# A hybrid block on one core: squares added up by VectorE, the last norm's roots behind the up projection, a ring of four in the down projection

## The chip, the cores and the metric

The kernel runs on one core of a Trainium2 chip. TensorE (PE) multiplies, VectorE (DVE) and ScalarE (ACT) work elementwise, GpSimd (POOL) helps in the attention, and SyncE (SP) issues the DMA transfers. Each engine works through its own program in order, and semaphores couple the programs. The metric is device time in microseconds (us).

## The reference

One sequence of 1024 tokens with width 1024 passes two hybrid attention layers, then one mixer layer with a feed-forward part, then a last norm:

```python
def rms_norm(x, g):
    return x * rsqrt(mean(x * x, -1) + 1e-6) * g

for i in range(2):                      # hybrid_layer
    mod = silu(c) @ ada_w[i] + ada_b[i]
    shift, scale, gate = split(mod, 3)
    h = rms_norm(x, norm_g[i]) * (1 + scale) + shift
    ...                                 # three kinds of attention, gated
    x = x + gate * (concat(o_mla, o_na, o_d) @ w_out[i])
h = rms_norm(x, attn_norm)
...                                     # gated linear attention, S5, RG-LRU
x = x + concat(mixers) @ w_out2
h = rms_norm(x, mlp_norm)
up, gv = split(h @ w_up, 2)             # 2816 columns each
up = causal_dwconv(up, conv_w, conv_b)  # three taps along the tokens
x = x + (gelu(up) * gv) @ w_down
out = rms_norm(x, final_norm)
```

## The kernel before, in words

Activations lie transposed: 128 features on the partitions, 1024 tokens along a row, so `x` is eight tiles of 128x1024. A float32 product is made of three products of a shorter format (`fp32r`): each operand is parted into a high part (`w_hi`, `h_hi`, a copy by ScalarE) and a low part (`w_lo`, `h_lo`, a subtraction by VectorE), and `mm3_wide` multiplies hi x hi, hi x lo and lo x hi. A tile of 128 output features over 1024 inputs is 48 products of 512 columns. Weight tiles come through two places of `w_raw`: `sp_tile` loads, `act_tile` and `dve_tile` part, `pe_tile` multiplies, and the load of a tile waits for the parting of the tile two before it.

**A norm.** `act_square` squares a tile of `x`, and `pe_sum` multiplies the squares by a matrix of 1/1024 in plain float32 (`sq,mean_d`), so that the mean of squares of each token stands on all partitions, in banks 6 and 7. `act_root` takes the logarithm and the exponential for the inverse root, `dve_root` refines it with one Newton step of three operations, and `dve_normed` and `act_normed` scale `x` and part it into `h`. This happens at four places: before layer 0, before layer 1, before the mixers (the number n is 0, 1 and 2) and before the feed-forward part (n is 3). For n = 1, 2 and 3 the sums stand among the tiles of the output projection ahead of them: tile t is multiplied, then the squares of tile t - 1 are summed.

**The output projections.** `pe_out1` (layers 0 and 1) and `pe_out2` (the mixers) multiply eight tiles; VectorE adds each to the residual, which SP has loaded before, and SP stores the sum to `x_all`. In layer 0 VectorE also computes the next layer's modulation among the tiles (`dve_mod`: eight operations a tile; `pe_mod` sums them on TensorE), and behind tile 1 its rope tables. In layer 1 VectorE prepares the parameters of S5, ending with `bb`, which TensorE transposes in two parts (`pe_s5_turn`, behind tile 6 and behind tile 7) and ScalarE evicts into `bt`.

**The way up.** 44 tiles alternate between `up` and `gv`. ScalarE evicts an `up` tile, VectorE makes the convolution of it (three operations on 1024 tokens), ScalarE applies Gelu, and VectorE multiplies by the `gv` tile straight from PSUM into `gg`.

**The way down.** For each half of the 1024 output features, 22 steps k: `act_down` and `dve_down` part 128 rows of `w_down` and one tile of `gg` into `wd3` and `gg3`, which have two places each, and TensorE adds products for four output tiles (`PART`, m) in four pairs of banks. With the last k of a half, `dve_add_down` adds the residual, `act_square_down` squares, and `dve_total` adds the squares up; one product at the end (`total,mean_d`) gives the last norm's mean.

## Time and profile before

| | us |
|---|---|
| median of 3 runs (3275.72 to 3284.5) | 3279.44 |
| the profiled execution | 3277.48 |
| its span in the profile | 3275.7 |
| TensorE busy | 3045.4 |
| VectorE busy | 1737.6 |
| ScalarE busy | 1160.0 |
| GpSimd busy | 388.0 |

The span is the time between the first and the last instruction; the rest of the execution lies around it. A busy TensorE is not one at its peak, since its clock has two levels and the ends of pipelined products are modelled; the view by stretches gives the granted clock (`PEclk`, 1.00 is full, 0.50 half). In the timeline each row has its start, its duration (of a run of equal instructions from first start to last end), the engine, the line, the operation with its tiles and their count; in brackets stand the idle time of the engine ahead of it and what ended that.

### The profile page before, as it was taken

Reading aid. Unit: us, or ns where it says so; the run is one execution under the profiler, and the core shown is the slowest. Engines: PE = TensorE matmul, PEld = TensorE weight load, DVE = VectorE, ACT = ScalarE, POOL = GpSimd, SP = SyncE. Lnnn points to the kernel's source line nnn. Section 1 sums busy time; section 2 is a strip of 40 time slices with the busy share of each in tenths; the row PEclk is TensorE's granted clock in tenths of the full one; section 3 lists DMA queues with packets and bytes.
Section 4 is the critical chain, followed back from the end, with each engine's and each line's share of the span. In section 5 each row is a group of like instructions: output and inputs, shape, how many; then the busy total and the mean of one; then the engine's idle time right before and its main releaser. Section 6 shows DMA issues by size and latency. Waiting matters only on the chain.

```text
span 3275.7 us, 40066 instructions
## 1 busy us (share of the span) xinstructions
PE 3045.4 (93%) x16688; PEld 2503.2 (76%) x16688; DVE 1737.6 (53%) x2567; ACT 1160.0 (35%) x2027; POOL 388.0 (12%) x330
## 2 busy tenths in 40 slices
PE   5999999899998999998999997999788999999996
PEld 3998877787776988877787775776566888887885
DVE  8124367767665133577767536998544323333344
ACT  2222466663313122557653313134322111212232
POOL 0042023421000160024410000000000000000000
PEclk8999999899999999998999998999699999999998
DMA  5111100000242111100000121010032111112112
GB/s 230 47 45 49 51 30 1 1 1 14 99 160 74 51 45 39 51 21 1 1 14 15 69 77 46 31 49 16 1 109 71 45 52 52 45 48 81 49 45 74
DMA packets 50852, 163.91 MB, mean 50 GB/s; under 512 B 8416, under 2 KB 12016, under 8 KB 48624
## 3 DMA queue, kind: packets, MB, share of 16 engines
q1 hardware_dynamic: 50672, 161.36, 14.0%
q8 instruction: 131, 2.15, 0.2%
q14 instruction: 49, 0.40, 0.0%
HBM read 144.56 MB, written 16.78 MB: 49 GB/s over the span
## 4 chain that ended last, share of the span: by engine, by line
PE 77%; DVE 11%; ACT 9%; issue 2%; DMA 2%; POOL 0%; SPq 0%; DVEq 0%; ACTq 0%; POOLq 0%
PE ps L360 71%; PE ps L375 5%; ACT e L378 3%; DVE at_nm L945 3%; ACT pt L378 1%; DVE acc_mod L387 1%; DMA wa<-ada 1%; DVE pt L1035 1%; ACT stk L378 1%; DVE x L387 0%; DVE stk L387 0%; DVE na_s L938 0%; ACT na_k L378 0%; DVE na_q L387 0%; DVE na_kl L387 0%
## 5 line engine op out<-in xcount | busy, mean ns | idle before, releaser
L378 ACT ACTIVATE w_hi<-w_raw 128x1024 fp32r<-128x1024 f32 (+3 forms) x155 | 150.5, 971 | 840.3 <-PE ps L360 815.0
L381 DVE TENSOR_TENSOR w_lo<-w_raw,w_hi 128x1024 fp32r<-128x1024 f32 (+3 forms) x155 | 176.5, 1139 | 435.1 <-ACT w_hi L378 434.8
L360 PE MATMUL ps<-h_hi,w_hi 128*128 128x512 f32 x1040 | 329.7, 399 | 45.5 <-DVE h_lo L381 22.7
L360 PE MATMUL ps<-w_hi,h_hi 128*128 128x512 f32 (+3 forms) x1024 | 356.5, 348 | 2.5 <-ACT lat_sq L378 1.7
L378 ACT ACTIVATE e<-ps,at_nm 128x1024 f32<-128x1024 f32 x224 | 249.5, 1114 | 302.4 <-DVE at_nm L945 277.8
L360 PE MATMUL ps<-w_lo,h_hi 128*128 128x512 f32 (+3 forms) x1024 | 353.7, 345 | 0.0
L360 PE MATMUL ps<-w_hi,h_lo 128*128 128x512 f32 (+3 forms) x1024 | 353.5, 345 | 0.0
L945 DVE TENSOR_REDUCE at_nm<-ps 128x1 f32<-128x1024 f32 x224 | 268.1, 1215 | 108.5 <-PE ps L360 107.3
L360 PE MATMUL ps<-h_lo,w_hi 128*128 128x512 f32 x1040 | 323.6, 393 | 0.0
L360 PE MATMUL ps<-h_hi,w_lo 128*128 128x512 f32 x1040 | 323.3, 392 | 0.0
L360 PE MATMUL ps<-stk,stk 96*128 96x512 f32 x832 | 260.3, 432 | 24.7 <-ACT stk L378 14.2
L360 PEld LDWEIGHTS ps<-h_hi,w_hi 128*128 128x128 f32 x1040 | 197.2, 190 | 95.2 <-issue 49.6
L360 PEld LDWEIGHTS ps<-h_lo,w_hi 128*128 128x128 f32 x1040 | 197.6, 190 | 41.9
L360 PEld LDWEIGHTS ps<-h_hi,w_lo 128*128 128x128 f32 x1040 | 197.2, 190 | 41.7
L360 PEld LDWEIGHTS ps<-w_hi,h_hi 128*128 128x128 f32 x1024 | 194.3, 190 | 22.6 <-issue 3.3
L360 PEld LDWEIGHTS ps<-w_lo,h_hi 128*128 128x128 f32 x1024 | 194.4, 190 | 16.4 <-issue 1.0
L360 PEld LDWEIGHTS ps<-w_hi,h_lo 128*128 128x128 f32 x1024 | 194.2, 190 | 15.3
L375 PE MATMUL ps<-ident,e 128*128 128x128 f32 x1280 | 176.8, 283 | 17.1 <-DVE e L387 13.7
L375 PEld LDWEIGHTS ps<-ident,e 128*128 128x128 f32 x1280 | 152.9, 147 | 50.5 <-ACT pt L378 25.0
L360 PEld LDWEIGHTS ps<-stk,stk 96*128 96x128 f32 x832 | 144.4, 195 | 59.2 <-ACT stk L378 15.3
L360 PE MATMUL ps<-g_hi,w_hi 128*128 128x512 f32 x384 | 127.2, 413 | 8.8 <-DVE g_lo L381 8.1
L360 PEld LDWEIGHTS ps<-v_diff,pt 128*128 128x128 f32 x1024 | 126.0, 200 | 2.8 <-DVE ot L1090 0.4
(355 smaller groups left out, 5163.1 us busy)
## 6 DMA issues: line engine op xcount, KB each, us to landing
wa<-ada SPq DMA_DIRECT2D x16, 1536.0 KB, 7.2
w_raw<-w_up SPq DMA_DIRECT2D x44, 512.0 KB, 3.4
w_raw<-w_out SPq DMA_DIRECT2D x24, 512.0 KB, 4.3
x_all<-x SPq DMA_DIRECT2D x24, 512.0 KB, 2.9
wd<-w_down SPq DMA_DIRECT2D x44, 256.0 KB, 2.5
na_bias<-na_bias SPq DMA_DIRECT2D x12, 768.0 KB, 4.1
x<-xT SPq DMA_DIRECT2D x16, 512.0 KB, 7.2
w_raw<-w_g SPq DMA_DIRECT2D x16, 512.0 KB, 3.4
```

The lines of the kernel that those rows point to most:

```text
L360: return pe.e.matmul(out, lhsT, rhs, start=start, stop=stop)
L375: return pe.e.transpose(out, in_, ident[:, :])
L378: return act.e.activation(out, in_, func, **kw)
L381: return dve.e.tensor_tensor(out, a, b, op)
L387: return dve.e.scalar_tensor_tensor(out, a, s1, b, op0, op1)
L945: dve.e.tensor_reduce(nm[:, half, q, m:m + 1], wide(2 * m if kind == "diff" else b), AX.X, ALU.max, negate=True).then_inc(*maxed.done(l, i ...
L1035: dve.e.tensor_copy(out, wide(4)[:, 0:out.shape[-1]]).then_inc(*p_dve.done(l, i))
```

## The change

For n = 1, 2 and 3, VectorE adds the first seven tiles of squares up (`dve_total`, six additions, into the place of the roots), and TensorE multiplies by the matrix only twice, behind the last tile (`pe_sums`). For n = 3 the norm is taken apart: `x` times the gain, without the roots, is parted into `h3` while the output projection runs (`act_up_input`, `dve_up_input`); `pe_sums(3)` stands behind the first tile of the way up, and VectorE multiplies each `up` tile by the roots as it evicts it and Gelu's result by the roots ahead of the product with `gv`. ScalarE no longer evicts `up`. The weights of the first two up tiles are parted in the loop of the output projection. On the way down, `wd3` and `gg3` have four places (`RING`); the loaded `wd` keeps two. The last four steps of each half are multiplied output tile by output tile: four steps for m = 0, then for m = 1, and so on. Tiles have moved in memory, with new waits for the stores of the residual.

```diff
@@ -294,14 +297,17 @@
-        gg = sb("gg", 6.25, [P, FT, S])
-        up = [sb(f"up{j}", 94.25 + 4.125 * j, [P, S + FFN_CONV - 1]) for j in range(2)]
-        cv = [sb(f"cv{j}", 102.5 + 4 * j, [P, S]) for j in range(2)]
+        h3 = [sb(n, kb, [P, DT, S], F32R) for n, kb in (("h3_hi", 6.25), ("h3_lo", 78.5))]
+        sq3, r3 = sb("sq3", 38.25, [P, 2, S]), sb("r3", 115, [P, S])
+        gg_parts = [sb("gg0", H0, [P, 16, S]), sb("gg1", 38.25, [P, FT - 16, S])]
+        gg = [gg_parts[t // 16][:, t % 16, :] for t in range(FT)]
+        up = [sb(f"up{j}", kb, [P, S + FFN_CONV - 1]) for j, kb in enumerate((74.375, 62.25))]
+        cv = [sb(f"cv{j}", 66.375 + 4 * j, [P, S]) for j in range(2)]
         cw, wd = sb("cw", 110.5, [P, FT, 4]), sb("wd", 111, [P, 2, HALF])
-        xl = sb("xl", H0, [P, DT, S])
-        wd3 = [sb(n, kb, [P, 2, HALF], F32R) for n, kb in (("wd_hi", H0 + 32), ("wd_lo", H0 + 36))]
-        gg3 = [sb(n, kb, [P, 2, S], F32R) for n, kb in (("gg_hi", H0 + 40), ("gg_lo", H0 + 48))]
-        dsq, total, dr = sb("dsq", H0 + 56, [P, 2, S]), sb("total", W0, [P, S]), sb("dr", W0 + 4, [P, S])
+        xl = sb("xl", 6.25, [P, DT, S])
+        wd3 = [sb(n, kb, [P, RING, HALF], F32R) for n, kb in (("wd_hi", W0 + 8), ("wd_lo", W0 + 16))]
+        gg3 = [sb(n, kb, [P, RING, S], F32R) for n, kb in (("gg_hi", 78.5), ("gg_lo", 94.5))]
+        dsq, total, dr = sb("dsq", 62.25, [P, 2, S]), sb("total", W0, [P, S]), sb("dr", W0 + 4, [P, S])
@@ -537,14 +543,20 @@
+        def squares(n):
+            return sq3 if n == 3 else sq
+
+        def roots(n):
+            return r3 if n == 3 else r
+
         def act_square(n, t):
...
-                act.wait_ge(*summed.by(n, t - 2))
-            fn(sq[:, t % 2, :], x[:, t, :], ACT.Square).then_inc(*squared.done(n, t))
+                act.wait_ge(*(totaled.by(n, max(t - 2, 1)) if n else summed.by(n, t - 2)))
+            fn(squares(n)[:, t % 2, :], x[:, t, :], ACT.Square).then_inc(*squared.done(n, t))
@@ -553,13 +565,31 @@
+        def dve_total(n, t):
+
+            if t:
+                dve.wait_ge(*squared.by(n, t))
+                if t > 1:
+                    dve.wait_ge(*totaled.by(n, t - 1))
+                sums, of = roots(n)[:, :], squares(n)
+                tt(sums, of[:, 0, :] if t == 1 else sums, of[:, t % 2, :], ALU.add).then_inc(*totaled.done(n, t))
+
+        def pe_sums(n):
+
+            claim_wide(6)
+            pe.wait_ge(*totaled.by(n, DT - 2))
+            mm_wide(6, full, mean_d[:, :], roots(n)[:, :], True, False)
+            pe.wait_ge(*squared.by(n, DT - 1))
+            mm_wide(6, full, mean_d[:, :], squares(n)[:, (DT - 1) % 2, :], False, True).then_inc(*summed.done(n, DT - 1))
+            free_wide(6, newtoned.by(n, "n1"))
+
         def act_root(n):
             act.wait_ge(*summed.by(n, DT - 1))
-            rsqrt(r[:, :], wide(6), rooted, n).then_inc(*rooted.done(n, "r"))
+            rsqrt(roots(n)[:, :], wide(6), rooted, n).then_inc(*rooted.done(n, "r"))
         def dve_root(n):
             dve.wait_ge(*rooted.by(n, "r"))
-            newton(r[:, :], sq[:, 0, :], wide(6), newtoned, n).then_inc(*newtoned.done(n, "r"))
+            newton(roots(n)[:, :], squares(n)[:, 0, :], wide(6), newtoned, n).then_inc(*newtoned.done(n, "r"))
@@ -1540,13 +1570,11 @@
-                if t:
-                    pe_sum(l + 1, t - 1)
...
-            pe_sum(l + 1, DT - 1)
+            pe_sums(l + 1)
@@ -1572,6 +1600,8 @@
+                if t:
+                    dve_total(l + 1, t - 1)
@@ -2413,39 +2443,46 @@
-                if t + 2 < DT:
-                    sp_tile(out2_tile(t + 2))
+                sp_tile(out2_tile(t + 2))
...
-            sp_tile(out2_tile(DT))
-            sp_tile(out2_tile(DT + 1))
...
         def pe_out2():
...
-                if t:
-                    pe_sum(3, t - 1)
-            pe_sum(3, DT - 1)
         def act_out2():
             act_mixed(OUT2_K[6:])
-            for t in range(DT):
-                if t + 1 < DT:
-                    act_tile(out2_tile(t + 1))
+            for t in range(DT + 1):
+                act_tile(out2_tile(t + 1))
...
-            act_square(3, DT - 1)
+                    act_up_input(t - 1)
...
+        def act_up_input(t):
+            fn(h3[0][:, t, :], x[:, t, :], ACT.Copy, scale=v2("mlp_norm", neg2)[:, t:t + 1]).then_inc(*h_hi_done.done(3, t))
+
+        def dve_up_input(t):
+            dve.wait_ge(*h_hi_done.by(3, t))
+            stt(h3[1][:, t, :], x[:, t, :], v2("mlp_norm", neg2)[:, t:t + 1], h3[0][:, t, :].bitcast(F32), ALU.mult,
+                ALU.subtract).then_inc(*h_done.done(3, t))
         def dve_out2():
             dve_mixed(OUT2_K[3:])
-            for t in range(DT):
-                if t + 1 < DT:
-                    dve_tile(out2_tile(t + 1))
-                dve.wait_ge(*x_in[t].by("res", 2))
-                dve.wait_ge(*projected.by(out2_tile(t)))
-                tt(x[:, t, :], wide(2 * (t % 2)), x[:, t, :], ALU.add).then_inc(*added.done(2, t))
+            for t in range(DT + 1):
+                if 0 < t < DT:
+                    dve_total(3, t - 1)
+                if t:
+                    dve.wait_ge(*added.by(2, t - 1))
+                    dve_up_input(t - 1)
+                dve_tile(out2_tile(t + 1))
+                if t < DT:
+                    dve.wait_ge(*x_in[t].by("res", 2))
+                    dve.wait_ge(*projected.by(out2_tile(t)))
+                    tt(x[:, t, :], wide(2 * (t % 2)), x[:, t, :], ALU.add).then_inc(*added.done(2, t))
@@ -2458,7 +2495,9 @@
         def pool_up():
-            pool.wait_ge(*g_parted.by(2, DT - 1))
+            pool.wait_ge(*h_done.by(3, DT - 1))
+            for t in (4, 6, 7):
+                pool.wait_ge(*x_out[t].by(3))
@@ -2466,21 +2505,17 @@
         def pe_up():
...
-                pe_tile(T, 2 * (j % 4), h, range(DT), (lambda k: h_done.by(3, k)) if j == 0 else None)
-                free_wide(2 * (j % 4), evicted.by(T) if j % 2 == 0 else ffn_dve.by("gg", j // 2))
+                pe_tile(T, 2 * (j % 4), h3, range(DT), (lambda k: h_done.by(3, k)) if j == 0 else None)
+                free_wide(2 * (j % 4), ffn_dve.by("gg" if j % 2 else "up", j // 2))
+                if j == 0:
+                    pe_sums(3)
         def act_up():
...
-                if j + 1 < N_UP:
+                if 0 < j < N_UP - 1:
                     act_tile(T + 1)
-                if kind == "up":
-                    if t >= 2:
-                        act.wait_ge(*ffn_dve.by("conv", t - 2, 2))
-                    else:
-                        act.wait_ge(*gla_set.by("up", t))
-                    evict_to(T, 2 * (j % 4), up[t % 2][:, FFN_CONV - 1:], ACT.Copy).then_inc(*evicted.done(T))
-                else:
+                if kind == "gv":
@@ -2488,19 +2523,28 @@
-                if j + 1 < N_UP:
+                if 0 < j < N_UP - 1:
...
-                    dve.wait_ge(*evicted.by(T))
+                    if t < 2:
+                        dve.wait_ge(*gla_set.by("up", t))
+                    if t == 0:
+                        for n in range(DT):
+                            dve.wait_ge(*x_out[n].by(3))
+                    dve.wait_ge(*projected.by(T))
+                    tt(a[:, FFN_CONV - 1:], wide(2 * (j % 4)), r3[:, :], ALU.mult).then_inc(*ffn_dve.done("up", t))
+                    dve.wait_ge(*ffn_dve.by("up", t))
...
+                    dve.wait_ge(*ffn_act.by("gelu", t))
+                    tt(c, c, r3[:, :], ALU.mult).then_inc(*ffn_dve.done("rooted", t))
+                    dve.wait_ge(*ffn_dve.by("rooted", t))
                     dve.wait_ge(*projected.by(T))
-                    dve.wait_ge(*ffn_act.by("gelu", t))
-                    tt(gg[:, t, :], wide(2 * (j % 4)), c, ALU.mult).then_inc(*ffn_dve.done("gg", t))
+                    tt(gg[t], wide(2 * (j % 4)), c, ALU.mult).then_inc(*ffn_dve.done("gg", t))
@@ -2529,32 +2573,41 @@
-            if i >= 2:
-                act.wait_ge(*down_pe.by(i - 2, PART - 1))
+            if i >= RING:
+                act.wait_ge(*down_pe.by(i - RING, PART - 1))
...
-            fn(wd3[0][:, i % 2, :], wd[:, i % 2, :], ACT.Copy).then_inc(*down_act.done("wd", i))
-            fn(gg3[0][:, i % 2, :], gg[:, k, :], ACT.Copy).then_inc(*down_act.done("gg", i))
+            fn(wd3[0][:, i % RING, :], wd[:, i % 2, :], ACT.Copy).then_inc(*down_act.done("wd", i))
+            fn(gg3[0][:, i % RING, :], gg[k], ACT.Copy).then_inc(*down_act.done("gg", i))
         def dve_down(i):
...
-            tt(wd3[1][:, i % 2, :], wd[:, i % 2, :], wd3[0][:, i % 2, :].bitcast(F32), ALU.subtract).then_inc(
+            tt(wd3[1][:, i % RING, :], wd[:, i % 2, :], wd3[0][:, i % RING, :].bitcast(F32), ALU.subtract).then_inc(
...
-            tt(gg3[1][:, i % 2, :], gg[:, k, :], gg3[0][:, i % 2, :].bitcast(F32), ALU.subtract).then_inc(
+            tt(gg3[1][:, i % RING, :], gg[k], gg3[0][:, i % RING, :].bitcast(F32), ALU.subtract).then_inc(
...
         def pe_down():
             for i, (o, k) in enumerate(DOWN):
-                pe.wait_ge(*down_dve.by("gg", i))
-                for m in range(PART):
-                    if k == 0:
-                        claim_wide(2 * m)
-                    mm3_wide(2 * m, [a[:, i % 2, m * P:(m + 1) * P] for a in wd3], [a[:, i % 2, :] for a in gg3], k == 0,
-                             k == FT - 1).then_inc(*down_pe.done(i, m))
-                    if k == FT - 1:
+                if k < FT - RING:
+                    pe.wait_ge(*down_dve.by("gg", i))
+                    for m in range(PART):
+                        pe_down_product(i, m)
+                elif k == FT - RING:
+                    for m in range(PART):
+                        for n in range(i, i + RING):
+                            pe.wait_ge(*down_dve.by("gg", n))
+                            pe_down_product(n, m)
...
+        def pe_down_product(i, m):
+            k = DOWN[i][1]
+            if k == 0:
+                claim_wide(2 * m)
+            mm3_wide(2 * m, [a[:, i % RING, m * P:(m + 1) * P] for a in wd3], [a[:, i % RING, :] for a in gg3], k == 0,
+                     k == FT - 1).then_inc(*down_pe.done(i, m))
@@ -2680,8 +2733,6 @@
-            act_tile(up_tile(0))
-            act_normed(3, None)
@@ -2703,8 +2754,6 @@
-            dve_tile(up_tile(0))
-            dve_normed(3, v2("mlp_norm", neg2), None)
```

(Left out: new semaphores, the constant RING = 4, the name `dve_total_down` for the old `dve_total` of the way down.)

## Rows read from the trace of the kernel before

**Rows 1.** The page: busy time of the engines, and the chain of waits.
```profile
PE 3045.4 (93%) x16688; PEld 2503.2 (76%) x16688; DVE 1737.6 (53%) x2567; ACT 1160.0 (35%) x2027; POOL 388.0 (12%) x330
...
PE 77%; DVE 11%; ACT 9%; issue 2%; DMA 2%; POOL 0%; SPq 0%; DVEq 0%; ACTq 0%; POOLq 0%
```

**Rows 2.** Busy by stretch: length, PE, PEld, DVE, ACT, POOL, PEclk, DMA share, GB/s.
```profile
2494.60:2525.60 31.00, 17.35 (x51) 11.08 (x50) 25.19 (x22) 13.58 (x13) 0.00 (x0) 0.78 0.30 87
2525.60:2994.80 469.20, 469.20 (x2071) 388.34 (x2069) 148.99 (x130) 89.41 (x87) 0.00 (x0) 1.00 0.14 46
```

**Rows 3.** Timeline, TensorE, sums in the output projections of layers 0 and 1.
```profile
941.74 1.88 PE L360 MATMUL ps<-sq,mean_d 128*128 128x512 f32 x4
...
1894.49 1.88 PE L360 MATMUL ps<-sq,mean_d 128*128 128x512 f32 x4
...
1945.08 1.88 PE L360 MATMUL ps<-sq,mean_d 128*128 128x512 f32 x4
```

**Rows 4.** Timeline, VectorE, layer 0 between its tiles 1 and 2.
```profile
934.99 4.54 DVE L387 SCALAR_TENSOR_TENSOR acc_mod<-wa,c_act,acc_mod 128x384 f32<-128x384 f32 x7
942.01 1.28 DVE L387 SCALAR_TENSOR_TENSOR x<-ps,mod,x 128x1024 f32<-128x1024 f32 x1 [2.48 <-PE ps L360]
943.21 1.22 DVE L381 TENSOR_TENSOR w_lo<-w_raw,w_hi 128x1024 fp32r<-128x1024 f32 x1
```

**Rows 5.** Timeline, TensorE's two transposes at the end of layer 1.
```profile
1950.75 1.97 PE L375 MATMUL ps<-ident,bb 128*128 128x128 f32 x8 [3.79 <-DVE bb L381]
...
1970.80 1.97 PE L375 MATMUL ps<-ident,bb 128*128 128x128 f32 x8 [3.58 <-ACT bt L378]
```

**Rows 6.** Stretches, TensorE alone: length, busy, PEclk, DMA share, GB/s.
```profile
1952.30:1956.00 3.70, 3.70 (x11) 0.50 0.01 4
1956.00:1960.00 4.00, 4.00 (x18) 0.92 0.00 0
...
2416.30:2424.00 7.70, 5.69 (x22) 1.00 0.51 185
```

**Rows 7.** Timeline, second output projection, around the start of tile 2.
```profile
2416.56 1.06 ACT L378 ACTIVATE w_hi<-w_raw 128x1024 fp32r<-128x1024 f32 x1 [18.43 <-DMA w_raw<-w_out]
...
2420.10 1.02 PE L360 MATMUL ps<-g_hi,w_hi 128*128 128x512 f32 x2
```

**Rows 8.** Timeline, behind the last tile of that projection.
```profile
2494.64 1.88 PE L360 MATMUL ps<-sq,mean_d 128*128 128x512 f32 x4
...
2499.29 1.11 ACT L378 ACTIVATE r<-ps,eps 128x1024 f32<-128x1024 f32 x1 [2.08 <-PE ps L360]
```

**Rows 9.** Timeline, VectorE: first Newton operation, and the first convolution.
```profile
2501.53 1.22 DVE L387 SCALAR_TENSOR_TENSOR sq<-ps,r 128x1024 f32<-128x1024 f32 x1 [5.40 <-ACT r L378]
...
2528.32 0.81 DVE L384 TENSOR_SCALAR cv<-up,cw 128x1024 f32<-128x1024 f32 x1 [1.92 <-ACT up L378]
2529.17 2.61 DVE L387 SCALAR_TENSOR_TENSOR cv<-up,cw,cv 128x1024 f32<-128x1024 f32 x2
```

**Rows 10.** Timeline, way down: one staging, and the turn between the halves.
```profile
3026.26 0.63 ACT L378 ACTIVATE wd_hi<-wd 128x512 fp32r<-128x512 f32 x1 [3.86 <-PE ps L360]
...
3027.88 1.23 DVE L381 TENSOR_TENSOR gg_lo<-gg,gg_hi 128x1024 fp32r<-128x1024 f32 x1 [0.26 <-ACT gg_hi L378]
...
3121.50 3.57 DVE L381 TENSOR_TENSOR xl<-ps,xl 128x1024 f32<-128x1024 f32 x3
...
3123.92 0.61 PE L360 MATMUL ps<-gg_hi,wd_hi 128*128 128x512 f32 x2
...
3127.25 2.54 DVE L381 TENSOR_TENSOR total<-total,dsq 128x1024 f32<-128x1024 f32 x2
...
3131.59 0.74 PE L360 MATMUL ps<-gg_hi,wd_hi 128*128 128x512 f32 x2 [2.06 <-DVE gg_lo L381]
```

**Rows 11.** Timeline, TensorE at the end: the last product and the last sum.
```profile
3245.55 0.61 PE L360 MATMUL ps<-gg_hi,wd_lo 128*128 128x512 f32 x2
3251.91 3.75 PE L360 MATMUL ps<-total,mean_d 128*128 128x512 f32 x4 [5.75 <-DVE total L381]
```

More of the change, by code:

```diff
@@ L105 @@
 GLA_GATES, GLA_SUM_LATER = (12, 15), 1
+RING = 4
 UP_TILES = [(kind, t) for t in range(FT) for kind in ("up", "gv")]
@@ L182, in build @@
         mod_mult, mod_summed, mod_done, tables = steps("mod_mult"), steps("mod_summed"), steps("mod_done"), steps("tables")
-        squared, summed, rooted, newtoned = steps("squared"), steps("summed"), steps("rooted"), steps("newtoned")
+        squared, totaled, summed = steps("squared"), steps("totaled"), steps("summed")
+        rooted, newtoned = steps("rooted"), steps("newtoned")
         scaled, h_hi_done, h_done = steps("scaled"), steps("h_hi_done"), steps("h_done")
@@ L2568, in dve_add_down, with dve_total_down @@
             tt(xl[:, t, :], wide(2 * (t % PART)), xl[:, t, :], ALU.add).then_inc(*down_dve.done("x", t))
-        def dve_total(t):
+        def dve_total_down(t):
             dve.wait_ge(*down_act.by("sq", t))
@@ L2599, in dve_downs @@
                         if m:
-                            dve_total(o * PART + m - 1)
-                    dve_total(o * PART + PART - 1)
+                            dve_total_down(o * PART + m - 1)
+                    dve_total_down(o * PART + PART - 1)
             dve.wait_ge(*down_act.by("root"))
```

## The prediction

> **What bounds the kernel now.** I read the page first: TensorE is busy 93% of the span and carries 77% of the chain of waits, so time is won only where TensorE works less or stands less [rows 1]. Then the stretches. From 2525.6 to 2994.8, the way up without its first tile, TensorE works all 469.2 us at granted clock 1.00: 2071 products, 0.2266 us each, so a tile of 48 products takes 10.88 us and nothing beside it matters [rows 2]. The stretch before it (2494.6 to 2525.6) is the other extreme: 17.35 of 31.0 us busy, clock 0.78. Last I read the timeline of each place that the diff touches.
>
> **The sums, layers 0 and 1.** Before, TensorE adds up squares after every tile, a `sq,mean_d` group of four records. In layer 1 four tiles and four sums take 1945.08 - 1894.49 = 50.6 us, 12.65 a tile; less 10.88, one sum costs TensorE 1.77 us [rows 2, 3]. In each layer sums 0 to 5 stand between tiles, sums 6 and 7 behind the last. The change does seven squares with six VectorE additions (nearest row, another subtraction of two 128x1024 tiles: 1.22 us, [rows 4]) and sends two sums behind the last tile.
>
> Layer 0: six sums, 6 x 1.77 = 10.6 us less. VectorE's additions lie beside TensorE's products except once: behind tile 1 it also writes the rope tables. There the modulation steps for tile 2 end at 934.99 + 4.54 = 939.53, and TensorE's sum behind tile 2 starts at 941.74, which leaves 2.2 us [rows 3, 4]. The shorter tile takes 1.8 of it, the addition ahead of these steps 1.2: TensorE's small products for the modulation wait 0.7 us. The residual, modulation and weight loads behind SP keep their order, and no other tile has the tables. **-9.9 us**, bounds -7.0 (the 0.7 in five tiles) and -10.6.
>
> Layer 1: five sums, -8.9. The sixth, at 1945.08, buys nothing: behind it TensorE stands 3.79 us until VectorE has built `bb` (1950.75), and `bb` hangs on tile 6, not on the sum [rows 5]. At the end the change loses: sum 6 ran at once behind tile 7, in the 3.58 us in which TensorE waits for ScalarE's eviction of `bt` (1970.80); now both sums stand behind the transposes. One more sum is 1.8 us at full clock, 3.5 at the half rate that [rows 6] show behind such a wait; I take 2.5 since the clock comes back halfway. **-6.4 us**, bounds -8.9 and -4.4.
>
> **Second output projection.** Sums 1 to 5 between tiles 2 and 7 go: 5 x 1.77 = -8.8 us. But tile 2 starts later. Its weights land at 2416.56, behind eight residual loads, and ScalarE takes them as before; VectorE parted them at once, and tile 2 began at 2420.10 behind sum 0 [rows 7]. Now VectorE's queue holds `dve_up_input(0)` ahead of that parting, and it waits for ScalarE's `w_hi`, square and new copy: 2416.56 + 3 x 1.0 = 2419.6, then 1.2 + 1.2, start at 2422.2: +2.1 us (bounds 1.7 and 2.5: one operation 0.4 off). Behind these queue only the residual addition of tile 1, which nobody needs before tile 3. TensorE then stands some 5.5 us where it stood 2.0 (7.70 less 5.69 busy). Behind the 2.0 us the clock was 1.00; behind the 3.79 us in layer 1 tile 7 had 3.7 us at 0.50 and 4.0 at a mean of 0.92 [rows 6], which cost 3.7 / 2 + 4.0 x 0.08 = 2.1 us. I take that (bounds 0 and 4.2). In later tiles this chain ends about 6 us behind the tile before, of 10.9.
>
> By the Trainium skill (TensorE: Matmul & The Clock Gate, What's actually happening) the half clock is the default, lifted only by steady work, and the instant of judging is not tied to the kernel. The rows agree on the two levels; by that page the sum would gain nothing certain from shorter waits and could pay the 2.1 at each wait that grows, which is a rival below.
>
> **Roots behind the way up.** Before, from the end of the last tile (2494.64) to the end of the first tile up (2525.62) passed 31.0 us: sums, roots, Newton, eight scalings, all with TensorE standing or at half clock [rows 2, 8]. After, the first tile up follows at once: 10.9 us. Its last slice is ready after parting, addition, square, copy and subtraction, about 5 us behind the last tile, and is wanted at 9.5. Then two sums, 3.5 us. Tile 1 up ends at 10.9 + 3.5 + 10.9 = 25.3. Tile 2 waits for its parting, which VectorE does behind the roots: sums 14.4, `Ln` and `Exp` 2.4 [rows 8], Newton 3.8, multiplication by the roots 1.2, convolution 0.8 + 2.6, parting 1.2 [rows 9] = 26.5: 1.2 us late. Together 15.6 against 31.0: -15.4. Nothing shows the evicting multiplication itself; its bounds are 0.8 (tensor-scalar) and 2.6 (two steps of the convolution), so the wait is 0.8 to 2.6.
>
> The rest of the way up stays on TensorE: a pair of tiles gives VectorE 1.2 + 3.4 + 1.2 + 1.2 + 2 x 1.2 = 9.5 of 21.8 us, and the parting behind the convolution ends 6.1 us after the tile before, wanted at 10.9. ScalarE loses its eviction. The stores of the residual, waited for only before the first multiplication, are long done. **This and the second projection: -8.8 + 2.1 + 2.1 - 15.4 = -20.0 us**, bounds -23 and -15.
>
> **The way down.** The start stays: the weights still have two places and queue behind the residual loads. At the turn from the first half to the second, tile by tile works against the ring. Counting from the first of the last sixteen products (1.36 us each, 21.8 in all), the place for the next step is freed by the 13th, at 17.7. Staging takes 3029.11 - 3026.26 = 2.9: 20.6. Only then do VectorE's additions run, three in 3.6 us, in all 8.3 us to the last total (so did they before, 3121.50 to 3129.79), then VectorE's share of the second staging, 0.7 + 1.2: 30.8, and 0.2 of releases: 31.0 [rows 10]. The second step's products start 9.2 us behind the block; before, 3131.59 - 3123.92 = 7.7. +1.5. The wait inside it grows from 2.06 to 2.7 us, between one that left the clock (2.0) and one that cost 2.1 (3.79) [rows 5, 6, 10]; I add 1.1. **+2.6 us**, bounds 0 and 4.2.
>
> At the end only the last tile's addition, square and total remain (three of 1.2 with a total between, 4.0 us) where 3251.91 - 3246.0 = 5.9 passed [rows 11]: **-1.9 us**, or -3.7 if the last sum runs at full clock (1.9 instead of 3.75), and 0 if nothing is won.
>
> **Sum.** -9.9 - 6.4 - 20.0 + 2.6 - 1.9 = -35.6 us against the profiled execution of 3277.5 (span 3275.7 and 1.8 around it): 3241.9, as 3242. The median before is 3279.4, 2 us higher, within its runs.
>
> **Rivals.**
> *The clock takes back more.* Every lengthened wait (`bb`, tile 2, the turn, the end of layer 1) restarts at half rate for a full 2.1 us beyond what I count: +2.1 x 3.5 = +7: 3249. For: four waits longer than before. Against: two of them already were at 0.50. [...] Chance 0.16.
> *The sums hid another bound in layers 0 and 1.* A tile of 10.9 us is then not reached because loads or VectorE end last; 16.3 us are lost: 3258. For: layer 0 moves three transfers per tile. Against: VectorE idles before each addition there. Chance 0.07.
> *Fewer losses:* tile 2 restarts warm, the turn costs nothing, the last sum is warm: -2.1 - 2.6 - 1.8: 3235. Chance 0.12.
> *VectorE becomes the bound of the way up.* The parting of tile T+2 stands behind multiplication and convolution; from 10.9 us behind the tile before, every microsecond is paid 22 times. If the chain took 13 instead of 6.1, TensorE would lose 2.1 x 22 = 46: 3288, slower. Against: that needs 6.9 us more in a chain whose durations are known. Chance 0.03.
> The forecast keeps 0.62, its own range 3237 to 3247.
>
> **How the numbers follow.** The bounds added up reach from 3231 to 3255, the layers' rival to 3258; 3233 to 3254 leaves out about 2 in 10. A measurement of this kernel can tell about 0.3% (10 us) from no change: only the slower rival and the corner beyond 3267 lie outside faster: 0.94, 0.03, 0.03.
>
> **What would show it.** Tile distance 1.8 us shorter in layer 0 and 10.9 in layer 1; two adjacent sums behind the `bb` transposes; TensorE idle near 5.5 us before tile 2 of the second projection, then 0.50; the first product up directly behind the last tile, sums behind its 48 products, about 1 us idle before tile 2; way up at 10.88 a tile; about 3 us idle before the second step of the second half; about 4 us before the last sum. A gap of more than 3 us before tile 2 up, or any stall repeating per pair, would make the prediction wrong.

## The result, and the profile after

The changed kernel takes 3240.95 us (median of 4 runs, 3238.75 to 3246.14) where the kernel before takes 3279.65 in the same comparison: ratio 0.9884, 95% interval 0.9866 to 0.9901. The forecast was 3242, its range 3233 to 3254. The profiled execution of after took 3238.75 us, span 3236.9. Two lines of its page, the busy times and the engines' shares of the chain of waits, answer to [rows 1]:

```profile
PE 3010.9 (93%) x16616; PEld 2487.7 (77%) x16616; DVE 1803.5 (56%) x2621; ACT 1139.7 (35%) x2005; POOL 387.8 (12%) x330
...
PE 76%; DVE 11%; ACT 9%; issue 2%; DMA 2%; POOL 0%; SPq 0%; DVEq 0%; ACTq 0%; POOLq 0%
```

TensorE lost 34.5 us of busy time and is as much the bound as before; VectorE gained 66 us beside it. Measured stretch by stretch, from the same instruction to the same instruction in both traces:

| stretch | forecast | measured |
|---|---|---|
| layer 0, first to eighth residual addition | -9.9 | 93.65 to 83.98: -9.7 |
| layer 1, first addition to the next stage's first product | -6.4 | -7.9 (tiles -8.8, the end of the layer +0.9) |
| second output projection, first addition to end of tile 7 | -4.6 | 88.7 to 84.4: -4.3 |
| end of that projection to tile 2 of the way up | -15.4 | 43.2 to 26.4: -16.8 |
| rest of the way up | 0 | +0.2 |
| way down, first product to third step | 0 | 15.29 to 13.63: -1.7 |
| third step to second step of the second half | +2.6 | 118.25 to 117.96: -0.3 |
| from there to the last sum, and behind it | -1.9 | -1.8, -0.2 |
| everything the diff doesn't touch | 0 | +6.65, -3.9, +1.05: +3.8 |
| sum | -35.6 | about -38.8 (the spans') |

*Layers 0 and 1.* VectorE's residual additions of after, five rows of its timeline (start, duration, operation, in brackets the idle time before), and the one TensorE row in layer 0 that waited between tiles behind the first:

```profile
947.23 1.28 DVE L393 SCALAR_TENSOR_TENSOR x<-ps,mod,x 128x1024 f32<-128x1024 f32 x1
...
982.48 1.28 DVE L393 SCALAR_TENSOR_TENSOR x<-ps,mod,x 128x1024 f32<-128x1024 f32 x1 [3.02 <-PE ps L366]
...
994.05 1.28 DVE L393 SCALAR_TENSOR_TENSOR x<-ps,mod,x 128x1024 f32<-128x1024 f32 x1 [3.03 <-PE ps L366]
...
1907.82 1.28 DVE L393 SCALAR_TENSOR_TENSOR x<-ps,mod,x 128x1024 f32<-128x1024 f32 x1 [6.01 <-PE ps L366]
...
1918.70 1.28 DVE L393 SCALAR_TENSOR_TENSOR x<-ps,mod,x 128x1024 f32<-128x1024 f32 x1 [4.67 <-PE ps L366]
```
```profile
947.37 0.83 PE L366 MATMUL ps<-ones,acc_mod 128*128 128x1 f32 x6 [0.57 <-DVE acc_mod L393]
```

The last four rows stand 11.57 us apart in layer 0 and 10.88 in layer 1, the bare tile of products (in layer 0 the small products of the modulation come on top). Before them VectorE idles 3.0 us or more, so TensorE ends last. The exceptions are two additions of layer 0 without idle time ahead of them: the first, as in the kernel before, and the third (947.23), which stands right behind the modulation steps that the rope tables delay. There TensorE waits 0.57 us, once, and the two distances beside that addition are 11.90 and 12.11 us.

The end of layer 1, TensorE of after:

```profile
1934.98 1.97 PE L381 MATMUL ps<-ident,bb 128*128 128x128 f32 x8 [5.52 <-DVE bb L387]
...
1954.29 1.97 PE L381 MATMUL ps<-ident,bb 128*128 128x128 f32 x8 [4.95 <-ACT bt L384]
1956.05 2.37 PE L366 MATMUL ps<-r,mean_d 128*128 128x512 f32 x4
1958.25 1.88 PE L366 MATMUL ps<-sq,mean_d 128*128 128x512 f32 x4
...
1969.96 1.19 PE L366 MATMUL ps<-h_hi,w_hi 128*128 128x512 f32 x2 [9.83 <-DVE h_lo L387]
```

Against [rows 5] the `bb` wait grew from 3.79 to 5.52, as much as the missing sum; behind the second transposes there are now two sums, the first partly at half clock (2.37 against 1.88), and the next stage's input is later by them.

*The second output projection.* Tile 2 starts, in TensorE's timeline of after, with

```profile
2408.25 1.19 PE L366 MATMUL ps<-g_hi,w_hi 128*128 128x512 f32 x2 [5.37 <-DVE w_lo L387]
...
2414.37 0.65 PE L366 MATMUL ps<-g_lo,w_hi 128*128 128x512 f32 x2
```

16.14 us behind the first addition, before 14.17; TensorE stood 5.37 us (forecast 5.5), and its first products took 1.05 us a pair until 2414.4, where the later ones take 0.6. The granted clock until then is half (columns as in [rows 6]):

```profile
2408.25:2414.37 6.12, 6.12 (x15) 0.50 0.50 171
```

*Roots behind the way up.* Timeline of after, TensorE, ScalarE and VectorE:

```profile
2487.41 1.88 PE L366 MATMUL ps<-r,mean_d 128*128 128x512 f32 x4
...
2489.12 1.88 PE L366 MATMUL ps<-sq,mean_d 128*128 128x512 f32 x4
...
2491.04 1.11 ACT L384 ACTIVATE r<-ps,eps 128x1024 f32<-128x1024 f32 x1 [10.89 <-PE ps L366]
...
2497.06 1.22 DVE L387 TENSOR_TENSOR up<-ps,r 128x1024 f32<-128x1024 f32 x1
...
2501.69 1.22 DVE L387 TENSOR_TENSOR w_lo<-w_raw,w_hi 128x1024 fp32r<-128x1024 f32 x1
...
2502.96 0.74 PE L366 MATMUL ps<-h_hi,w_hi 128*128 128x512 f32 x2 [1.07 <-DVE w_lo L387]
```

The two sums follow the first tile up (`r,mean_d` at 2487.41), the roots lie beside tile 1, and tile 2 waits 1.07 us for its parting behind them (forecast 1.2). The evicting multiplication takes 1.22 us. In the rest of the way up TensorE is busy 457.26 of 460.38 us and VectorE 198.76; the 3.12 us left are TensorE's wait before the first product down, 3.05 in the kernel before. The two stretches of after, in the columns of [rows 2]:

```profile
2476.53:2502.96 26.43, 25.36 (x105) 19.35 (x103) 13.12 (x12) 8.72 (x9) 0.20 (x2) 1.00 0.28 82
2502.96:2963.34 460.38, 457.26 (x2017) 378.43 (x2017) 198.76 (x172) 68.67 (x66) 0.00 (x0) 1.00 0.15 48
```

*The way down,* TensorE of after: its third step, the turn, and the last sum ([rows 10, 11] before):

```profile
2976.97 0.73 PE L366 MATMUL ps<-gg_hi,wd_hi 128*128 128x512 f32 x2 [0.83 <-DVE gg_lo L387]
...
3090.74 0.73 PE L366 MATMUL ps<-gg_hi,wd_hi 128*128 128x512 f32 x2 [0.17 <-DVE xl L387]
...
3094.93 0.73 PE L366 MATMUL ps<-gg_hi,wd_hi 128*128 128x512 f32 x2 [2.56 <-DVE gg_lo L387]
...
3213.41 3.50 PE L366 MATMUL ps<-total,mean_d 128*128 128x512 f32 x4 [3.94 <-DVE total L387]
```

The turn's wait is 2.56 us (and 0.17 before it), the end's 3.94, where 2.06 and 5.75 were.

### The profile page after: what moved, and what is told of

The parts are those of the page before. It is cut to its first block, busy times and chain, and to the rows that moved or that the text cites. A ratio compares the mean times of both kernels' runs of the same rounds, so it can differ in the third digit from the quotient of the medians.

```text
span 3236.9 us, 39989 instructions
## 1 busy us (share of the span) xinstructions
PE 3010.9 (93%) x16616; PEld 2487.7 (77%) x16616; DVE 1803.5 (56%) x2621; ACT 1139.7 (35%) x2005; POOL 387.8 (12%) x330
## 3 DMA queue, kind: packets, MB, share of 16 engines
q8 instruction: 131, 2.15, 0.3%
## 4 chain that ended last, share of the span: by engine, by line
PE 76%; DVE 11%; ACT 9%; issue 2%; DMA 2%; POOL 0%; SPq 0%; DVEq 0%; ACTq 0%; POOLq 0%
PE ps L366 71%; PE ps L381 5%; ACT e L384 4%; DVE at_nm L975 3%; ACT pt L384 1%; DVE acc_mod L393 1%; DMA wa<-ada 1%; ACT stk L384 1%; DVE stk L393 0%; DVE pt L1065 0%; DVE na_s L968 0%; ACT na_k L384 0%; DVE na_q L393 0%; DVE na_kl L393 0%; DMA w_raw<-w_out 0%
## 5 line engine op out<-in xcount | busy, mean ns | idle before, releaser
L387 DVE TENSOR_TENSOR w_lo<-w_raw,w_hi 128x1024 fp32r<-128x1024 f32 (+3 forms) x155 | 176.3, 1138 | 424.1 <-ACT w_hi L384 424.0
L366 PE MATMUL ps<-stk,stk 96*128 96x512 f32 x832 | 259.0, 431 | 24.6 <-ACT stk L384 14.2
L366 PEld LDWEIGHTS ps<-w_hi,h_lo 128*128 128x128 f32 x1024 | 194.4, 190 | 15.3
L366 PEld LDWEIGHTS ps<-stk,stk 96*128 96x128 f32 x832 | 144.1, 195 | 59.4 <-ACT stk L384 15.3
L366 PE MATMUL ps<-g_hi,w_hi 128*128 128x512 f32 x384 | 124.1, 405 | 15.3 <-DVE g_lo L387 8.1
```

The costliest lines, as they stand in the source:

```text
L366: return pe.e.matmul(out, lhsT, rhs, start=start, stop=stop)
L387: return dve.e.tensor_tensor(out, a, b, op)
```

## The experiments

All are edits of the changed kernel. Ratios are to the kernel before, timed beside it on the same chip; single executions have none.

**The sums back on TensorE in layers 0 and 1.**
```diff
+                if t:
+                    pe_sum(l + 1, t - 1)
...
-            pe_sums(l + 1)
+            pe_sum(l + 1, DT - 1)
```


> The changed kernel with the sums of layers 0 and 1 back on TensorE, eight a layer among the tiles. Theory (each sum between two tiles costs TensorE 1.77 us on the path): 9.7 us more in layer 0 and 7.9 in layer 1, tile distance in layer 1 back from 10.88 to 12.65; the time is the changed kernel's 3241 and 17.6: 3258 to 3259. Rival (the tiles had another bound, or the change's gain there was drift of untouched stretches): within 4 us of 3241.

Measured 3255.53, ratio 0.9937 (0.9915 to 0.9959): 14.6 us above the changed kernel, by ratios 0.0053, 17 us. Its layer 1 takes 74.12 us between the first and the seventh addition, as before; its layer 0 takes 95.28 from the first to the eighth, 1.6 more than before, all of it ahead of the second. The two layers' term is shown.

**The way down as before.**
```diff
-RING = 4
+RING = 2
...
-                if k < FT - RING:
+                if True:
```
(with the places freed behind the last step of each half, as before)


> The changed kernel with the way down as it was: two places, all steps one after the other. Theory (ring and tile-by-tile end win 1.8 us at the end and lose 1.4 at the turn): 0.4 us more, 3241.4, and from step three of the first half to the second step of the second half 1.4 us less. The wait ahead of step three, 2.70 us before and 0.83 after the change, belongs to the loads, not to the ring, so it can take either value here. Rival (the ring of four is what shortened that wait): 2.7 us there again, and 3243 to 3244.

Measured 3240.0, ratio 0.99 (0.9874 to 0.9925): the change's two edits there are worth nothing that can be told, as forecast (+2.6 - 1.9). The rows of the turn and the end show why, both waits are those of before, and from the third step to the second step of the second half pass 116.49 us, 1.5 less than in after (expected 1.4):

```profile
3093.82 0.72 PE L366 MATMUL ps<-gg_hi,wd_hi 128*128 128x512 f32 x2 [2.07 <-DVE gg_lo L387]
...
3214.12 3.75 PE L366 MATMUL ps<-total,mean_d 128*128 128x512 f32 x4 [5.75 <-DVE total L387]
```

But the rival falls: with two places the third step waits for nothing in this execution.

**Roots alone** (both edits above together).


> Both of the two undone: only the roots behind the way up remain of the change, with the second projection's sums on VectorE. Theory: 21 us less than the kernel before, 3258.5 to 3259.5; tile 2 of the second projection begins 16 us behind the residual addition of tile 0 as in the changed kernel. Rival (the parts are not additive, the clock gives back what is won): under 15 us less than before, above 3265.

Measured 3255.59, ratio 0.9938 (0.9915 to 0.996): 19.6 us below the kernel before. The forecast had -20.0 for the second projection and the roots. Its third step, again with two places:

```profile
2995.28 0.74 PE L366 MATMUL ps<-gg_hi,wd_hi 128*128 128x512 f32 x2 [1.30 <-DVE gg_lo L387]
```

So this wait was 2.70 before, 0.83 after, and 0 and 1.30 in these two, two places in three of the four, and 2.73 with four places in the kernel with all edits together below: the ring doesn't set it. What the step waits for is the landing of its weights. In the kernel before, TensorE's third step and the stretch behind it (columns as in [rows 6]), and ScalarE's parting of that step's weights; last, that parting in after:

```profile
3013.34 0.73 PE L360 MATMUL ps<-gg_hi,wd_hi 128*128 128x512 f32 x2 [2.70 <-DVE gg_lo L381]
...
3014.70:3018.00 3.30, 3.30 (x10) 0.51 0.26 79
...
3010.45 0.63 ACT L378 ACTIVATE wd_hi<-wd 128x512 fp32r<-128x512 f32 x1 [12.31 <-DMA wd<-w_down]
...
2974.07 0.63 ACT L384 ACTIVATE wd_hi<-wd 128x512 fp32r<-128x512 f32 x1 [10.71 <-DMA wd<-w_down]
```

The parting starts 12.4 us behind the first product down in the one profile of before, and 10.3 to 11.3 behind it in the twelve others, with two places and with four; the third step itself starts 15.3 us behind that product before and 13.5 to 14.2 in the others. Whether another part of the change brings the load in sooner or the one profile of before is an outlier, no run here shows.

**Step by step in the first half, tile by tile only at the end.**
```diff
-                if k < FT - RING:
+                if o == 0 or k < FT - RING:
```


> The changed kernel, but the first half of the way down ends step by step as before; ring of four and the tile-by-tile end of the second half stay. Theory (the ring's places are freed too late at the turn when four steps are interleaved): TensorE waits about 2.1 us before the second step of the second half and nowhere else at the turn, which is 1.4 us less than the changed kernel: 3239.6. Rival (the turn costs the same whatever the order, since additions, squares and staging stand in one queue either way): 3241.

Measured 3235.1 (3233.47 to 3237.49), ratio 0.9879 (0.9854 to 0.9903), too near to the changed kernel's 0.9884 to tell by time. The trace tells: the wait at the turn is half the forecast (1.08 us of 2.1), and 115.64 us pass from the third step to the second of the second half, 2.3 less than in after (expected 1.4).

```profile
2975.39 0.73 PE L366 MATMUL ps<-gg_hi,wd_hi 128*128 128x512 f32 x2 [1.39 <-DVE gg_lo L387]
...
3091.03 0.73 PE L366 MATMUL ps<-gg_hi,wd_hi 128*128 128x512 f32 x2 [1.08 <-DVE gg_lo L387]
```

So tile by tile pays at the end and costs at the turn.

**Tile 2's parting ahead of the next stage's input.**
```diff
+                dve_tile(out2_tile(t + 1))
                 if t:
                     dve.wait_ge(*added.by(2, t - 1))
                     dve_up_input(t - 1)
-                dve_tile(out2_tile(t + 1))
```


> The changed kernel, but in the second output projection VectorE parts the next tile's weights ahead of the new input subtraction. Theory (tile 2 starts late because the parting stands behind a subtraction that waits for ScalarE's square and copy): tile 2 begins 12.9 us behind the residual addition of tile 0 instead of 16.1, TensorE idles about 2 us there instead of 5.4 and the clock stays at 1.00, so the distance from tile 0's addition to tile 7's falls from 84.7 to 79 or 80 us. Rival (the weights' own transfer is the whole wait, the order on VectorE does not matter): 84.7 again.

One execution, 3233.65 us. TensorE stands 2.15 us instead of 5.37, restarts at full clock, 12.92 us behind the first addition, and from the first to the eighth addition pass 78.6 us instead of 84.7 (82.3 to 84.7 in the nine profiles with the changed kernel's order there):

```profile
2404.12 0.70 PE L366 MATMUL ps<-g_hi,w_hi 128*128 128x512 f32 x2 [2.15 <-DVE w_lo L387]
```

The forecast's +2.1 and +2.1 there were this queue position, wait and restart. (Shorter than before, too: there sum 0, which waited 2.01 us for its square, stood ahead of tile 2.)

**The product over the totals ahead of the last transposes in layer 1.**
```diff
+                    if t == DT - 1:
+                        pe_sum_first(2)
                     pe_s5_turn(t - DT + 2)
```


> The changed kernel, but in layer 1 the product over the seven squares added up stands ahead of the second S5 transpose, in TensorE's wait for ScalarE's eviction. Theory (the change moved one sum out of that wait onto the path): the wait falls from 4.95 to about 3.2 us, and from tile 7's addition to the first product of the next stage pass 18.3 to 18.9 us instead of 20.5. Rival (what stands behind the transposes is set by the clock's restart, and a shorter wait changes nothing): 20.5.

One execution, 3221.08 us, some 18 below what this edit was expected to reach. Its wait at the second transposes falls from 4.95 to 3.23 us, and 17.47 us pass from the eighth addition to the next stage's first product, where 18.3 to 18.9 were expected. It is taken up with its repeat, below.

**Staging three steps ahead at the turn** (on top of step by step in the first half).
```diff
+        def to_stage(i):
+            if i == FT - 1:
+                return range(FT, FT + 3)
+            return () if i in (FT, FT + 1) or i + 1 == len(DOWN) else (i + 1,)
```


> The changed kernel with the first half of the way down step by step and, at the turn, steps one to three of the second half parted ahead of the additions and squares. Theory (the ring of four has the places, only the order on ScalarE and VectorE leaves them empty): no wait over 0.3 us at the turn; 1.1 us less than with the first half in steps alone (115.6 us from the third step to the second step of the second half), so 114.5. Rival (the additions, now behind three stagings, hold the banks): TensorE waits at the first step of the second half for 1 us or more.

One execution, 3228.37 us. TensorE has no wait at the turn at all, and 114.28 us pass from the third step to the second step of the second half (expected 114.5). From the first product down to the last sum it takes 246.5 us, 3.6 less than in after.

**All of these together,** and tile 2 up parted ahead of the roots; beside it the changed kernel again.


> The changed kernel with the three reorderings together (weights parted ahead of the input subtraction, the sum ahead of the second S5 transpose, staging ahead at the turn with the first half in steps), and the weights of the way up's third tile parted ahead of the roots. Theory: 5.5 + 1.8 + 3.4 + 1.0 = 11.7 us less than the changed kernel on the same chip, ratio to the kernel before near 0.985, and no wait before the third tile of the way up. Rival (each wait removed comes back at the next place in line): within 4 us of the changed kernel.

> The changed kernel as it is, beside the one with the reorderings on the same chip: ratio to the kernel before 0.988 to 0.989 by theory; a rival by which the first measurement was drift would put it above 0.992.

Together 3215.58 (5 runs), ratio 0.982 (0.9794 to 0.9846); the changed kernel in the same comparison 3240.74, ratio 0.989 (0.9873 to 0.9907). That is 25 us less than the changed kernel, twice the 11.7 that its parts promised, and TensorE no longer waits before tile 2 of the way up (1.07 us in after). Its runs lie wide apart: 3206.84, 3213.78, 3215.58, and 3225.67, 3231.82.

**The early product again, in several runs, and the together kernel without it.**


> The same kernel as the one with the product over the totals ahead of the transposes, now timed in several rounds. In its one profile, the stretch from layer 1's eighth residual addition to the second output projection's first one took 428.9 us, 13.8 less than in the changed kernel (442.7), though only two products stand in another order there; most of it lies 300 us further on, where the granted clock was 0.97 instead of 0.78 in a 50 us piece of the mixers' work. Theory: that is one lucky execution, and the edit is worth about 2 us: ratio to the kernel before 0.988 to 0.989, and the profile shows two long pieces of low clock (27 to 31 us each) in that stretch, as the changed kernel's do. Rival: the earlier start (some 7 us) of the work behind it decides the clock there each time: ratio 0.982 to 0.984, the stretch 429 us again and one long piece of low clock.

> All of the together kernel's edits but the product over the totals ahead of the transposes. By the theory of a lucky clock its ratio to the kernel before is that of the together kernel to within its interval (0.982, 0.979 to 0.985) plus 0.0006. By the rival, that the edit itself keeps the clock up in the mixers, this kernel loses the stretch's 14 us and the edit's own 2: ratio 0.9865 to 0.988 and a stretch of 442 to 446 us between layer 1's eighth residual addition and the second output projection's first.

The early product alone: 3238.13, ratio 0.9871 (0.9851 to 0.9892), in two groups, 3225.70 and 3225.78 against 3238.13 to 3240.24. Together without it: 3228.96, ratio 0.9857 (0.984 to 0.9874), all four within 3225.72 to 3233.26. The early product's interval holds the theory's 0.988 to 0.989 and not the rival's 0.982 to 0.984, so the gain doesn't come each time. But it isn't one lucky execution either: 6 of 11 executions of the kernels with this edit are in the lower group, while of the 28 timed runs of the changed kernel and its variants without it none lies more than 5 us below its kernel's median. The ratio without the edit lies between its two expectations, and its interval touches both; its stretch from layer 1's eighth addition to the second projection's first is the rival's, 446.1 us. Times alone are a weak ground for groups of 12 to 15 us, since the 30 runs of the kernel before beside all these reach from 3268.28 to 3285.14; the traces are a better one. The end of layer 1 in two executions of this one kernel, one of the lower group (3221.08) and one of the upper (3240.24), TensorE's timeline:

```profile
1945.22 1.88 PE L366 MATMUL ps<-r,mean_d 128*128 128x512 f32 x4
1950.33 1.09 PE L381 MATMUL ps<-ident,bb 128*128 128x128 f32 x8 [3.23 <-ACT bt L384]
1951.26 1.88 PE L366 MATMUL ps<-sq,mean_d 128*128 128x512 f32 x4
1962.97 1.19 PE L366 MATMUL ps<-h_hi,w_hi 128*128 128x512 f32 x2 [9.83 <-DVE h_lo L387]
```
```profile
1951.32 1.88 PE L366 MATMUL ps<-r,mean_d 128*128 128x512 f32 x4
1956.42 1.97 PE L381 MATMUL ps<-ident,bb 128*128 128x128 f32 x8 [3.23 <-ACT bt L384]
1958.18 3.62 PE L366 MATMUL ps<-sq,mean_d 128*128 128x512 f32 x4
1971.63 1.19 PE L366 MATMUL ps<-h_hi,w_hi 128*128 128x512 f32 x2 [9.83 <-DVE h_lo L387]
```

Same order, same wait of 3.23 us, but transposes and sum run at full clock in the first and at half clock in the second: 17.47 and 20.04 us from the eighth addition to the next stage's first product. 280 us later 140 us of work that no edit touches, by stretch (columns as in [rows 2]), again the lower group's and the upper's:

```profile
2243.00:2383.00 140.00, 97.14 (x544) 67.24 (x545) 94.00 (x100) 57.40 (x56) 0.20 (x1) 0.79 0.09 33
```
```profile
2251.70:2391.70 140.00, 95.95 (x498) 67.23 (x498) 92.87 (x99) 57.81 (x56) 0.20 (x1) 0.72 0.02 7
```

At granted clock 0.79 TensorE gets 544 records done, at 0.72 498. The largest difference lies in a piece of 30.7 us, which starts 311.3 us behind the next stage's first product, TensorE alone (columns as in [rows 6]), the lower group's and the upper's:

```profile
2274.30:2305.00 30.70, 16.84 (x168) 0.87 0.00 1
```
```profile
2283.00:2313.70 30.70, 29.09 (x166) 0.50 0.00 1
```

Almost the same products keep TensorE busy 16.84 us in the one and 29.09 in the other. From the next stage's first product to the second projection's first addition, the first execution takes 411.45 us, the second 422.15. The together kernel's profile is of the first kind in both places (17.47 and 411.44); all eleven others are of the second (18.85 to 22.18, and 421.0 to 424.1), the kernel before among them. In the two of the first kind this work has one long spell of half clock, which begins 334 us behind the next stage's first product; in the eleven others it has two, of 27 to 31 us each, and the first begins 311 to 316 us behind it. In these thirteen profiles the end of layer 1 at full clock and the shorter stretch behind it always go together; neither was forced, so what decides between them stays open.

Without the early product, the gain of the rest agrees with what its parts promised (11.7 - 1.8 = 9.9): 10.8 us by the ratios (0.989 - 0.9857), each of which has an interval of 5.6 us to either side. Against the two profiles of the changed kernel its trace has 3.6 to 5.6 less in the second projection (79.13 against 82.74 and 84.69), 3.6 to 5.2 on the way down and 1.3 on the way up: 8.5 to 12.1 together.

## Why the prediction was right

The total fits better than its terms. Over all stretches of the table but the untouched ones, the profile of after is 42.5 us shorter where 35.6 were forecast: the turn, the third step, the end of layer 1 and the roots all came out lower, by 2.9, 1.7, 1.6 and 1.4 us. The untouched stretches, 3.8 us longer in after, took more than half of that back. So the mechanisms below carry the forecast, but that 3242 lies 1 us from the measured median is partly luck.

**Layer 0** (-9.9, measured -9.7) and **the tiles of layer 1** (-8.9, measured -8.8): right, and shown by the kernel with the sums put back. The rival of another bound is excluded: VectorE idles before each addition but layer 0's first and third, and the third is the delay by the rope tables, foreseen as 0.7 us and measured as 0.57.

**The end of layer 1** (+2.5, measured +0.9): two sizes. The sums behind the transposes cost +1.65 in the profile of after (18.85 to 20.5), and 21.9 to 22.2, that is 3.0 to 3.3 more than before, in five of the six other executions with that order (20.5 in the sixth); 2.5 lies in the middle of that. The other 0.75 is a clock that came back sooner behind `bb`: from the seventh to the eighth addition pass 19.88 us, before 20.62.

**The second output projection** (+2.1 wait, +2.1 restart): right in size (+2.0; the sums' gain behind it was 6.3 of 6.7), and the parting moved ahead took both away. How long the half clock lasts behind this wait varies, too: the changed kernel's second profile takes 82.74 us for the eight additions, 2 less than the first.

**Roots behind the way up** (-15.4, measured -16.8): the mechanism as described, one size wrong. The prediction read 2525.62 as the end of the first tile up; it was the start of its last slice, and that tile ended at 2527.00. So 1.4 us too few were taken off. TensorE's rows of before, the last slice and the first products of the next tile:

```profile
2525.62 0.63 PE L360 MATMUL ps<-h_hi,w_hi 128*128 128x512 f32 x2
...
2527.00 0.61 PE L360 MATMUL ps<-h_hi,w_hi 128*128 128x512 f32 x2
```

The 15.6 for after holds: sums, first tile and waits came out as worked out, 1.07 for 1.2. The roots alone measured -19.6 for this and the term before, forecast -20.0.

**The way down's turn** (+2.6, measured -0.3): the wait was right (0.17 + 2.56 against 2.06, forecast 2.7 inside), and so was the price of the order without a restart, +1.5: with the way down as before the stretch is 1.5 us shorter than in after. The restart term was wrong for this execution: no low clock follows at 3095, while before, in the same stretch, had lost 1.7 us to one at 3014.7, behind the third step's wait. In the profile of the changed kernel run again, the granted clock of the 32 us from the turn is 0.95 where it is 1.00 in after. Of the six profiles with this turn, three lose nothing behind the 2.5 us of its wait and three 1.7 us. So +1.1 for a restart was a mean over two outcomes, 0 and about 1.7.

**The end** (-1.9, measured -1.8): right.

**What wasn't forecast:** the third step's earlier start (-1.7), which the ring doesn't set and whose cause stays open, and with it the low clock that before had behind that step's wait (another 1.7, in the turn's stretch); and +3.8 us in stretches with no edit. Layer 0's first addition stands at 914.99 in the one profile of before and between 916.7 and 923.3 in the twelve others, whose start does the same work; before has too few profiles to tell a shift from scatter.

The rival in which the clock takes back 2.1 us more at each of four waits (3249) was not met: the restarts behind `bb` and at the turn were cheaper than counted. The rival of fewer losses (3235) was met in part: the turn restarted at full clock in the profile of after, but tile 2 of the second projection restarted at half clock, and the last sum took 3.50 us, not 1.9. The rival in which VectorE bounds the way up was not met: it is busy 198.76 of 460.38 us there. By the Trainium skill (TensorE: Matmul & The Clock Gate, What's actually happening) the instant of judging isn't tied to the kernel. The two executions above, alike in order and wait and unlike in clock (1.09 and 1.97 us for the transposes), agree with that.

## What to carry to other kernels

Where one engine carries the chain, price a removed operation by the distance between tiles, and then look where the vacated time ends: in a wait that hung on something else (`bb`) it buys nothing. When work is moved to an idle engine, its place in that engine's queue matters more than its duration: one parting moved ahead of an input nobody waited for gave back 4 to 6 us. Take a clock restart as one of two outcomes with a price each, and don't credit an edit with an execution that drew the better one before it has been timed in several.

## What the hardware showed beside that

One reordered product, which shortened a wait by 1.7 us, came with two groups of times, 12 to 15 us apart for the kernel with this edit alone, and the same kernel fell into either; the medians of the early product alone (3238.13) and of the together kernel (3215.58) lie in different groups, with 2 of 5 and 3 of 5 runs in the lower one. Behind the same idle time at the same place TensorE restarted at either level: after 3.23 us the eight transposes took 1.09 or 1.97 us.
